# One trunk layer on eight cores: output-projection halves at the ends of head pairs, the last prompt tile beside the last group norm, halo tokens and gates with channels on partitions

### Which function is being tuned?

```python
sh1, sc1, gt1, sh2, sc2, gt2 = split(silu(cond) @ w_mod + b_mod, 6)   # cond: the context's or the sample's vector
h  = rmsnorm(x, g_mix_pre) * (1 + sc1) + sh1
oa, ob = attention_a(h), attention_b(h)                     # 8 + 8 heads of 64
y  = concat(rmsnorm(oa, g_a), rmsnorm(ob, g_b)) @ w_out     # norms over each group of 512
x  = x + gt1 * rmsnorm(y, g_mix_post)
h  = rmsnorm(x, g_ffn_pre) * (1 + sc2) + sh2
u  = h @ w_up                                               # 1024 -> 5632
u  = u[t-1] * conv_w[0] + u[t] * conv_w[1] + u[t+1] * conv_w[2] + conv_b
gate, val = split(u)
x  = x + gt2 * rmsnorm((silu(gate) * val) @ w_down, g_ffn_post)
```

### Which lines change?

1. In sample attention the w_out halves of prompt tiles 0 to 2 go to the ends of the head pairs, behind the pair's outputs and ahead of the next pair's. Tile 3 goes behind attention, one half on each side of the last group norm's sums; its squares are ScalarE's.
2. Of tile 4's w_out product the four chunks of the group that is normalized earlier are multiplied ahead of the last group's ("woA").
3. The halo tokens are held with channels on partitions: 64 matmuls of 2 columns ("hy") make their w_out product, VectorE squares and sums, a float32 matmul with ones ("hs") adds over partitions, and VectorE and ScalarE do the rest ("hx", "hh"). Before, they were rows on 2 partitions, with GpSimd, a transpose of their own and a flag multiply behind it.
4. The gates gt1 and gt2 are made like the other modulation columns, channels on partitions, and written by two DMAs of single elements to a DRAM scratch from which they are broadcast to all partitions as before. The second pair of gates moves from behind attention into it.
5. The last square of the last group is VectorE's, the modulation of tile 3 goes into its eviction, which two engines share, and the PSUM banks of the up projections turn in another order.

```diff
-    more = {2: [("cm", 8)], 9: [("cm", 9)]}
-    for y in range(4):
-        k = 4 + 8 * y
-        for d, x in ((0, [("wo", y, 0)]), (4, [("wo", y, 1)]), (6, [("rs", y)]), (7, [("res", y), ("nq", 10 + y)]), (9, [("nr", 10 + y)]),
-                     (10, [("nx", 10 + y)]), (12, [("t2", y)] + ([("m2P", 0)] if y == 1 else []))):
+    ends = [k + 2 for k in range(len(UNITS_O)) if last_of_pair(NUP + k)]
+    more = {2: [("cm", 8)], 7: [("cm", 9)], 19: [("gt", 10)], ends[6]: [("gt", 11)]}
+    for y in range(3):
+        more.setdefault(ends[2 * y], []).append(("wo", y, 0))
+        k = ends[2 * y + 1]
+        for d, x in ((0, [("wo", y, 1)]), (2, [("rs", y)]), (3, [("res", y), ("nq", 10 + y)]), (5, [("nr", 10 + y)]), (6, [("nx", 10 + y)]),
+                     (7 if y < 2 else 8, [("t2", y)] + ([("m2P", 0)] if y == 1 else []))):
             more.setdefault(k + d, []).extend(x)
...
-    s += more[len(oa) - 1] + [("gt", 10)] + more[len(oa) + 1] + [("gt", 11)] + oa[-1] + [("m2P", 1)]
-    s += [("wo", 6, 0), ("wo", 6, 1), ("wo", 4, 0), ("wo", 4, 1), ("rs", 6), ("res", 6), ("wo", 5, 0), ("rs", 4), ("res", 4), ("nq", 14), ("wo", 5, 1)]
-    s += [("nr", 14), ("nx", 14), ("nq", 15), ("rs", 5), ("nr", 15), ("nx", 15), ("up", 0), ("res", 5), ("t2", 6), ("nq", 16), ("nr", 16), ("nx", 16), ("up", 1), ("t2", 4), ("up", 2), ("t2", 5)]
+    s += [("m2P", 1), ("wo", 3, 0)] + oa[-1] + [("wo", 3, 1), ("woA", 4, 0), ("woA", 4, 1), ("rs", 3), ("res", 3), ("nq", 13)]
+    s += [("wo", 4, 0), ("wo", 4, 1), ("nr", 13), ("nx", 13), ("wo", 5, 0), ("rs", 4), ("res", 4), ("t2", 3), ("wo", 5, 1), ("nq", 14), ("hy",)]
+    s += [("nr", 14), ("nx", 14), ("rs", 5), ("up", 0), ("hs", 0), ("res", 5), ("hx",), ("nq", 15), ("t2", 4), ("up", 1), ("hs", 1)]
+    s += [("nr", 15), ("nx", 15), ("hh",), ("up", 2), ("t2", 5)]
...
-UP_PP = [3, 0, 1, 2]
+UP_PP = [0, 1, 3, 2]
...
+            elif k == "hy":
+
+                for ob in range(8):
+                    for c in range(8):
+                        ins = pe.e.matmul(ps[BANKS[st][0]][:, 2 * ob:2 * ob + 2], lhsT=wo[:, c, ob * 128:(ob + 1) * 128], rhs=OTnO[:, c, 0:NO:NO - 1],
+                                          start=(c == 0), stop=(c == 7))
+                ins.then_inc(pe_halo.h, pe_halo.tick("y"))
+            elif k == "hs":
+                n = st[1]
+                pe.wait_ge(dve_norm, "ones")
+                pe.wait_ge(dve_y, ("hsq", n))
+                ins = pe.e.matmul(ps[BANKS[st][0]][:, 0:2], lhsT=ones32[:], rhs=hss[:, 2 * n:2 * n + 2], start=True, stop=True)
...
-        pe.wait_ge(dve_norm, "h2O")
-        pe.wait_ge(act_norm, ("h2O", 5))
+        pe.wait_ge(dve_norm, ("h2", 5))
+        pe.wait_ge(act_norm, ("h2", 5))
+        pe.wait_ge(dve_y, "h2H")
...
+                if n == 23:
+
+                    dve.wait_ge(dve_attn, ("ot", n))
+                    dve.wait_ge(pe_gn, 4)
+                    dve.e.tensor_tensor(out=sq[:, 3, :], in0=OT[1][:, 3, :], in1=OT[1][:, 3, :], op=ALU.mult).then_inc(dve_attn.h, dve_attn.tick("sq"))
...
+            elif k == "hy":
+
+                dve.wait_ge(pe_halo, "y")
+                dve.e.tensor_copy(out=hraw[:], in_=ps[BANKS[st][0]][:, 0:16].rearrange("p (k r) -> p r k", r=2)).then_inc(dve_y.h, dve_y.tick("hfree"))
+                dve.wait_ge(dve_y, "hfree")
+                for r in range(2):
+                    ins = dve.e.scalar_tensor_tensor(out=hjunk[:, r, :], in0=hraw[:, r, :], scalar=1.0, in1=hraw[:, r, :], op0=ALU.mult, op1=ALU.mult,
+                                                     accum_out=hss[:, r:r + 1])
...
-            elif st == ("res", 6):
-
-                pool.wait_ge(l_xh, "in")
-                pool.wait_ge(act_y, ("yrs", 6))
-                pool.wait_ge(dve_y, ("yst", 6))
-                pool.e.tensor_scalar_mul(out=ytmp2[:], in0=ytmp2[:], scalar1=smY[0:2, 2, 3:4]).then_inc(pool_halo.h, pool_halo.tick("t"))
-                pool.wait_ge(pool_halo, "t")
-                pool.e.tensor_tensor(out=xH[:], in0=xH[:], in1=ytmp2[:], op=ALU.add).then_inc(pool_halo.h, pool_halo.tick("x"))
...
+                for r in range(2):
+                    sp.e.dma_start(out=bass.AP(gscr, w * 2048 + r * 1024, [[1, 128], [128, 8]]), in_=Gcol[:, w, r:16:2],
+                                   allow_slow_non_contiguous=True).then_inc(s_gate[w].h, s_gate[w].tick("all", 16))
```

More of the change, by code:

```diff
@@ L209, in bank_table @@
         k = st[0]
-        if k in ("nq", "nr", "nx", "mod", "m2P", "rs", "res", "fin"):
+        if k in ("nq", "nr", "nx", "mod", "m2P", "rs", "res", "fin", "hx", "hh"):
+            continue
+        if k == "woA":
+            st = ("wo", st[1], st[2])
+        elif st in banks:
             continue
@@ L227, in bank_table @@
                 b = (4, 5)
-        elif k == "wo" and st[1] in (4, 5):
+        elif k in ("wo", "woA") and st[1] in (4, 5):
             b = (2 * (st[1] - 4) + st[2],)
-        elif k == "t2" and st[1] >= 4:
+        elif k == "t2" and st[1] >= 3:
             b = (4, 5)
@@ L268 @@
 ROPES = [st for st in SCHED if st[0] in ("qbO", "kbW")]
-Y_OF_NORM = {10: 0, 11: 1, 12: 2, 13: 3, 14: 6, 15: 4, 16: 5}
+Y_OF_NORM = {10 + y: y for y in range(6)}
 NORM_OF_Y = {y: i for i, y in Y_OF_NORM.items()}
@@ L284, in sem @@
         return Sem(nc, name, plan)
-    pe_tp, pe_cm, pe_pj, pe_qk, pe_pv, pe_gn, pe_wo, pe_up, pe_down = (
-        sem("pe_" + x) for x in ("tp", "cm", "pj", "qk", "pv", "gn", "wo", "up", "down"))
+    pe_tp, pe_cm, pe_pj, pe_qk, pe_pv, pe_gn, pe_wo, pe_halo, pe_up, pe_down = (
+        sem("pe_" + x) for x in ("tp", "cm", "pj", "qk", "pv", "gn", "wo", "halo", "up", "down"))
     act_norm, act_ev, act_attn, act_y, act_ffn = (sem("act_" + x) for x in ("norm", "ev", "attn", "y", "ffn"))
     dve_norm, dve_ev, dve_attn, dve_y, dve_ffn = (sem("dve_" + x) for x in ("norm", "ev", "attn", "y", "ffn"))
-    pool_cast, pool_rope, pool_sq, pool_gate, pool_halo, pool_a = (sem("pool_" + x) for x in ("cast", "rope", "sq", "gate", "halo", "a"))
-    l_id, l_cst, l_rope, l_ckv, l_swm, l_wo, l_wd, l_xh = (sem("l_" + x) for x in ("id", "cst", "rope", "ckv", "swm", "wo", "wd", "xh"))
+    pool_cast, pool_rope, pool_sq, pool_a = (sem("pool_" + x) for x in ("cast", "rope", "sq", "a"))
+    l_id, l_cst, l_rope, l_ckv, l_swm, l_wo, l_wd = (sem("l_" + x) for x in ("id", "cst", "rope", "ckv", "swm", "wo", "wd"))
     l_xp = [sem("l_xp%d" % i) for i in range(4)]
@@ L304, in emit @@
     keep = Arena(nc, 16512, 55936)
-    cst = keep.take("cst_s", [128, 304], F32)
+    cst = keep.take("cst_s", [128, 384], F32)
     identb = keep.take("identb", [128, 128], BF16)
@@ L316, in emit @@
     xO = keep.take("xO", [128, 2, D], F32)
-    xH = keep.take("xH", [2, D], F32)
+    ones32 = keep.take("ones32", [128, 128], F32)
+    Gcol = keep.take("Gcol", [128, 2, 16], F32)
+    ABh = keep.take("ABh", [128, 2, 2, 8], F32)
+    hraw = keep.take("hraw", [128, 2, 8], F32)
+    ht = keep.take("ht", [128, 2, 8], F32)
+    hjunk = keep.take("hjunk", [128, 2, 8], F32)
+    hss = keep.take("hss", [128, 4], F32)
+    hrs = keep.take("hrs", [128, 4], F32)
     Gbc = keep.take("Gbc", [128, 2, D], F32)
@@ L398, in emit @@
     HB = [hb_.take("HB%d" % i, [128, 2, HBW], BF16) for i in range(2)]
-    bg2_ = Arena(nc, tail + 1024, tail + 9344)
-    bg.append(bg2_.take("bg1", [2, 2, 2, 512], F32))
     h2_ = Arena(nc, tail + 9344, tail + 9344 + 12352)
@@ L421, in emit @@
     bcol = cst[:, 238:302].rearrange("p (w a n) -> p w a n", w=2, a=2)
+    gbcol = cst[:, 302:334].rearrange("p (w n) -> p w n", w=2)
+    gpcol = cst[:, 334:366].rearrange("p (w n) -> p w n", w=2)
+    xhT = cst[:, 366:382].rearrange("p (r k) -> p r k", r=2)
     def on_act(i):
@@ L455, in bank_free @@
                 k = p[0]
-                if k == "gt" and p[1] >= 10:
-                    pe.wait_ge(act_norm, p)
-                elif k == "cm" or k == "gt":
+                if k == "cm" or k == "gt":
                     pe.wait_ge(dve_norm, p)
@@ L549, in condition @@
                                       start=(kc == 0), stop=(kc == 7))
[L550 to L556, removed]
             ins.then_inc(pe_cm.h, pe_cm.tick(st))
@@ L671, in tensor_program @@
                 transposes(st, NORM_OF_Y[st[1]])
-            elif k == "cm":
+            elif k in ("cm", "gt"):
                 condition(st)
-            elif k == "gt":
-                gate(st)
             elif k in ("K", "kv", "V", "qa", "qb", "KT", "qaO", "qbO", "kaW", "kbW", "vaW", "vbW", "vx"):
@@ L684, in tensor_program @@
                 n = 256 if g < 4 else NO
-                pe.wait_ge(pool_sq, 4 * g + 3)
+                pe.wait_ge(pool_sq, 4 * g + (3 if g < 5 else 2))
+                if g == 5:
+                    pe.wait_ge(dve_attn, "sq")
                 for c in range(4):
@@ L688, in tensor_program @@
                 ins.then_inc(pe_gn.h, pe_gn.tick(g))
-            elif k == "wo":
+            elif k in ("wo", "woA"):
                 y, hf = st[1], st[2]
-                p = 2 if y == 6 else 128
```

(151 more changed lines are left out.)

89 lines of the change are left out of this document (34 added, 55 removed).

### What did one profiled run look like?

One profiled execution on the slowest core, in us unless ns is written; L12 is line 12 of the kernel. 1 busy time (PEld: TensorE's weight loads), 2 busy tenths in 40 slices (PEclk: granted clock), 3 DMA queues, 4 the chain that ended last, 5 costly groups with the idle time before them and its releaser, 6 DMA issues.

```text
span 447.3 us, 7190 instructions; the slowest of 8 cores (441.9 to 447.3 us)
## 1 busy us (share of the span) xinstructions
PE 354.2 (79%) x2522; PEld 191.9 (43%) x2556; DVE 222.0 (50%) x377; ACT 186.9 (42%) x340; POOL 127.1 (28%) x150
## 2 busy tenths in 40 slices
PE   0401799858786998788785938999999999999994
PEld 0301443334344644444241415556556555444441
DVE  0301222375456242746665445887777777432322
ACT  3600022973444334555362355754554555232111
POOL 8110212221116521131125350565444433300000
PEclk9999999968899799989698969999999999999998
DMA  8999999994759999998888078499999000011121
GB/s 201 172 145 172 150 213 275 228 168 68 103 101 178 172 153 154 129 151 133 118 102 119 1 123 161 70 152 162 172 166 170 5 0 1 0 48 47 49 89 53
DMA packets 21915, 54.54 MB, mean 122 GB/s; under 512 B 1770, under 2 KB 3050, under 8 KB 21620
## 3 DMA queue, kind: packets, MB, share of 16 engines
q0 software_dynamic: 16528, 43.11, 62.2%
q1 hardware_dynamic: 5064, 9.92, 7.5%
q10 hardware_dynamic: 288, 1.05, 0.8%
HBM read 88.26 MB, written 5.78 MB: 210 GB/s over the span
## 4 chain that ended last, share of the span: by engine, by line
PE 65%; DMA 10%; DVE 7%; issue 6%; ACT 6%; POOL 4%; DVEq 0%; ACTq 0%; another core or an unknown queue 0%; POOLq 0%
PE pp L662 25%; PE pp L732 13%; PE pp L496 13%; DMA wka<-w_a 10%; PE pp L701 5%; PE pp L654 2%; ACT PT L866 1%; PE pp L608 1%; PE pp L488 1%; PE pp L556 1%; PE pp L625 1%; DVE OTnP L1091 1%; PE pp L573 1%; PE pp L589 1%; DVE OT L1076 1%
## 5 line engine op out<-in xcount | busy, mean ns | idle before, releaser
L662 PE MATMUL pp<-h2T,wu 128*128 128x260 bf16 (+1 forms) x690 | 117.2, 329 | 2.7 <-ACT h2T L910 1.8
L662 PEld LDWEIGHTS pp<-h2T,wu 128*128 128x128 bf16 x704 | 68.8, 98 | 49.5 <-issue 4.5
L918 ACT ACTIVATE ta<-pp,cst_s 128x772 f32<-128x772 f32 x44 | 43.4, 992 | 45.4 <-PE pp L662 45.4
L1264 POOL TENSOR_TENSOR aT<-ta,ta 128x772 bf16<-128x772 f32 x22 | 40.1, 1825 | 74.3 <-DVE ta L1130 54.2
L866 ACT ACTIVATE PT<-pp 128x516 bf16<-128x516 f32 (+5 forms) x52 | 41.6, 811 | 46.7 <-PE pp L608 27.8
L732 PE MATMUL pp<-wd,aT 128*128 128x512 bf16 x259 | 56.9, 379 | 0.5 <-POOL aT L1264 0.2
L1127 DVE SCALAR_TENSOR_TENSOR ta<-pp,cst_s,ta 128x771 f32<-128x771 f32 x44 | 44.8, 1019 | 19.7 <-ACT ta L918 19.6
L1130 DVE SCALAR_TENSOR_TENSOR ta<-pp,cst_s,ta 128x771 f32<-128x771 f32 x44 | 44.9, 1021 | 5.0 <-DVE ta L1127 0.5
L1223 POOL TENSOR_TENSOR sq<-OT 128x256 bf16<-128x256 f32 (+1 forms) x24 | 19.1, 795 | 89.7 <-DVE OT L1076 87.5
L732 PEld LDWEIGHTS pp<-wd,aT 128*128 128x128 bf16 x264 | 25.8, 98 | 31.4 <-issue 0.5
L488 PE MATMUL pp<-identb,xn 128*128 128x128 bf16 (+1 forms) x136 | 13.1, 253 | 32.2 <-DVE xn L955 25.0
(11 more groups left out here) (182 smaller groups left out, 500.0 us busy)
## 6 DMA issues: line engine op xcount, KB each, us to landing
wm<-w_mod POOLq DMA_DIRECT2D x12, 1024.0 KB, 17.7
wu<-w_up POOLq DMA_DIRECT2D x22, 512.0 KB, 10.1
wd<-w_down POOLq DMA_DIRECT2D x11, 512.0 KB, 16.5
HB<-nabias POOLq DMA_DIRECT2D x4, 580.5 KB, 10.4
xws<-xw POOLq DMA_DIRECT2D x4, 512.0 KB, 73.5
wo<-w_out POOLq DMA_DIRECT2D x1, 2048.0 KB, 24.2
Gbc<-gscr SPq DMA_DIRECT2D x2, 1024.0 KB, 12.8
y_p<-xP SPq DMA_DIRECT2D x8, 256.0 KB, 2.5
```

Of the source, the lines that this page charges most:

```text
L662: ins = pe.e.matmul(pu[:, lo:hi], lhsT=wu[g % NWU][:, kc, gv, :], rhs=h2T[:, kc, lo:hi], start=(kc == 0), stop=(kc == 7))
L918: act.e.activation(out=ta[g % 2][gv][:], in_=pp[UP_PP[u % 4]][:, 0:NH2], func=AF.Identity, bias=cbT[:, ch:ch + 1], scale=cwT[:, ch, 1:2]). ...
L1264: pool.e.tensor_tensor(out=aT[:, g, :], in0=ta[g % 2][0][:], in1=ta[g % 2][1][:], op=ALU.mult).then_inc(pool_a.h, pool_a.tick(g))
```

### What were the times without the change?

| | |
|---|---|
| time, median of 3 runs | 446.46 us |
| the profiled execution: its time / its span | 448.67 us / 447.3 us |
| spans of the eight cores | 441.9 to 447.3 us |
| TensorE (PE) matmuls busy | 354.2 us, 79% |
| VectorE (DVE) / ScalarE (ACT) / GpSimd (POOL) busy | 222.0 / 186.9 / 127.1 us |
| up projections (L662), busy | 117.2 us in the records |
| condition columns (L548), 32 matmuls of 2 columns for each of 8 quarters of the modulation | 7.8 us in 256 matmuls |
| down projections (L732), busy | 56.9 us in the records |

### What was predicted before the run?

TensorE was taken to wait in a serial stretch before the up projections, where any earlier start reaches the end. Savings of 8.5 + 13 = 21.5 us, 20 of them taken, gave 426.5 us, range 420 to 436.

### Faster or slower?

The edit cost 2.3% of the run time.

The changed kernel takes 457.0 us (454.5 to 459.9) against 446.5: ratio 1.0231, 95% interval 1.0193 to 1.027. It is slower; whether by more than 2% the interval leaves open. It was forecast at 426.5 us. Some executions show a lower granted TensorE clock on some cores and take longer (one of the kernel before took 498.9 us); ratios compare executions without this.

A forecast was written before the change was run, and what follows sets the result against it.

The forecast's parts named there:

- Attention, forecast 8.5 us shorter: Sample attention: 7 us of TensorE's waits filled and 1.5 us less work, so the stretch ends about 8.5 us earlier.
- The halves of the output projection and the gates: At six pair ends in attention: this work fills 7 us of TensorE's 9.0 us wait for the output tile.
- the tail: From attention's end to the steady up projections: 29 us instead of 42.1, 13 us less.
- GpSimd's halo rows: Behind attention: TensorE's 7.2 us wait for these rows goes.
- the two gates: Behind attention: two gates of 1.89 us and the 1.8 us wait between them go.
- the idle time ahead of the last group's product: Behind attention: the 4.92 us wait for the normalized group is filled with tile 3 and half of tile 4.
- the halo's narrow product: Behind attention: the halo's 5.22 us becomes 64 narrow matmuls, 1.9 us by estimate.
- VectorE's chain of about 25 us: Behind attention: this chain should set the length of the stretch, 29 us instead of 42.1.
- The way to slower that was named: Behind attention: TensorE waits behind VectorE's queue, eight handovers of 2.8 us; over 50 us there, about 455 in all; slower: 0.03.
- the sum itself: Whole kernel: 8.5 us in attention plus 13 us behind it, 21.5 us less, of which 20 was taken.
- about 1 us each: In attention: estimated TensorE time for each of the two gates, made in columns.

### Why was the prediction wrong?

**The main cause.** The gates are written to DRAM as 2 x 1024 single elements of 4 bytes while the core loads w_out and the modulation weights w_mod on the same DMA engines. The loads are held up: two quarters of w_mod, issued before sample attention, took 38.9 and 44.3 us to land instead of 13.4 and 17.9. TensorE stands 27.6 us in sample attention for them (22.98 and 4.65 us on the slowest core), and this takes away more than the 20.6 us that the rest of the change gives (8.3 in attention, 12.3 behind it). With those stores written as 32-byte runs and nothing else touched but the order of the gates' channels, the kernel took 427.5 us, 0.950 of the time of the kernel before on that chip; with single elements it took 457.0 us, 1.023 of it. With the same element store added to the kernel before, that kernel went from 449.5 to 483.5 us in one execution. On its slowest core 15.0 us of that is a wait for a quarter of w_mod, and another wait, up to 15.5 us, is for the gates themselves, whose own store stood behind the elements. On four cores that have the first wait (14.3 to 18.0 us) and not the second, the spans still grew from at most 447.3 us to at least 467.2.

**Attention, forecast 8.5 us shorter: right but for the loads.** The halves of the output projection and the gates were put where TensorE waited 9.0 us at the ends of head pairs, and 0.5 us of those waits is left. Without the two waits for w_mod the stretch lasts 57.5 us instead of 65.8, 8.3 less. With the stores in runs it is 6.3 less, with 4.4 us of wait for w_mod still in it on that core.

**The steps from attention's end to the steady up projections (the tail), forecast at 29 us instead of 42.1: the number right, its limit only in part.** They took 29.8 us on the slowest core, 26.3 on five of the other seven, and 26.3 with the stores in runs. GpSimd's halo rows, the two gates and the idle time ahead of the last group's product left the path; the halo's narrow product took 1.89 us, as estimated. On the slowest core 1.8 us of idle time without a named releaser and one stretch of eight matmuls (3.34 us instead of 1.89) make most of the difference to 26.3. From 264.8 to 268.2 us the granted clock is 0.54 there, mostly the lower of its two levels (1.2 GHz of 2.4); in the 2.8 us before TensorE was busy for 0.6. With the stores in runs the clock is 1.00 throughout this stretch. The idle time that remains otherwise is 1.8 to 2.0 us at a time, for the halo's second reduction on ScalarE, the last eviction and a normalized tile. It was said that VectorE's chain of about 25 us would set this stretch. With the stores in runs VectorE is busy 20.6 of 26.2 us there, but the chain of waits followed back from the end runs 10.8 us through TensorE, 6.4 through ScalarE and 4.3 through VectorE, so all three set it together.

**The way to slower that was named: wrong.** It was said that TensorE would stand behind VectorE's and ScalarE's small halo steps, growing the tail over 50 us. The halo's reductions cost one wait of 2.0 us. The time named for that case, about 455 us, came close to the measured one by luck, for another reason; its own terms (29 + 8 x 2.8 us of tail, attention 8.5 us shorter) add up to some 447.

**The step that failed** is the sum itself: a term was missing. It counted the gates as TensorE's work, "about 1 us each", which they were (0.94 to 1.1 us for 32 matmuls), and left out the other half of that edit: how the columns get back to rows. The diff shows the two element-wise stores, 8 KB a pair of gates, and the prediction gave them neither a term nor a reason for having none. The cost went with the number of elements and fell on other transfers: 53.4 us to the landing of w_out instead of 24.2, besides the two quarters of w_mod. With half of the elements the wait for w_mod was 11.0 to 14.5 us on the eight cores, with all 21.8 to 28.3, with none 1.1 to 4.4. Against 32-byte runs the elements are both smaller and eight times as many; which of the two costs was not separated. With the store in runs the kernel's ratio, 0.950, is that of the forecast, 0.955, within its interval, so the terms that were counted came out in sum.

The Trainium skill, "DMA: Bandwidth & Descriptors", section "Rules for kernel authors", says that a strided last dimension lowers to one descriptor per element and should be rearranged to be contiguous. The trace agrees: the profile counts 5920 packets under 512 B instead of 1770, 4150 more for two stores of 2048 elements each. The section "Specifications" of that page of the Trainium skill puts the smallest transfer for full rate at 512 B, below which the DMA engine reads, modifies and writes. Here 32-byte runs, far below that, landed in 6.2 us and left 1.1 to 4.4 us of wait for w_mod; runs and single elements both lie below that line, so it does not tell them apart in this case.

### What carries over to other kernels?

Read every new DMA in a diff by its packets: here 8 KB in single elements held up megabytes of loads that share the engines, and the wait then showed at a consumer far from the edit, under the name of another tensor. When a layout moves from rows to partitions, price the way back as well. And when a forecast is missed by a wait that was not in the trace before, look at what else its queue's engines carried at that time before doubting the stages that were forecast.

### What was not expected of the hardware?

- The loads slowed far more than the small packets' own share shows. For about 15 us after the first 1024 elements had been recorded (130 to 145 us) the queue of GpSimd's loads moved 74 packets (41 to 81 on the eight cores) and the store's queue 33, nearly a standstill; with the stores in runs the first moved 692 in that time. Only from 145 us on did the two queues of the changed kernel move packets one for one (325 and 309 from 145 to 152 us). With half of the elements, one DMA of them, there is the same gap, 70 load packets from 130 to 148 us, so a second store of elements waiting behind the first is not needed for it. What the engines did in it the trace does not show, and it stays open.
- A DMA issued behind the elements held its issuing engine: where the element store was added to the kernel before, the next issue on that queue took 5.1 to 31.0 us on the eight cores (27.96 on the slowest) for one instruction that otherwise took 0.63 to 0.74.
- In the changed kernel VectorE stood 1.5 to 8.8 us before a stream shuffle at 136 to 143 us on seven of eight cores, with a releaser that the profile can't name (another core or an unknown queue); with half of the elements it was 1.3 to 7.4 us on six of eight; with the first store in runs it is on none. The kernel before with the element store added does not show it on any core, so the element store alone does not bring it; by which way it reaches VectorE was not shown. In the same runs sample attention starts at other times: 164.6 to 171.0 us on the eight cores of the changed kernel, 160.2 to 166.4 with the stores in runs, 162.6 to 166.3 in the kernel before.
